# Conv taps of two chunks moved into an earlier block of VectorE's work

**Profiler page.** One profiled execution on the slowest core, in us unless ns is written; L12 is line 12 of the kernel. 1 busy time (PEld: TensorE's weight loads), 2 busy tenths in 40 slices (PEclk: granted clock), 3 DMA queues, 4 the chain that ended last, 5 costly groups with the idle time before them and its releaser, 6 DMA issues. The chain is left out here.

```text
span 2607.4 us, 37427 instructions
## 1 busy us (share of the span) xinstructions
PE 2229.6 (86%) x14085; PEld 2044.7 (78%) x14102; DVE 1338.9 (51%) x2216; ACT 596.2 (23%) x1066; POOL 801.2 (31%) x591
## 2 busy tenths in 40 slices
PE   5959988967289998666667879699999999999997
PEld 5829988932079998555445679698999999999997
DVE  5089998079959992395677454433111111111123
ACT  4152212223031211132233331222210111111112
POOL 4102211134011221257667412434222231222231
PEclk9988998989599999886688999899999999999999
DMA  5001112223032221467877434411111111111112
GB/s 178 21 17 50 47 45 89 84 72 75 1 126 90 92 66 41 163 212 265 279 222 229 136 129 139 157 48 40 41 40 53 44 36 53 41 46 43 49 32 93
DMA packets 229221, 240.04 MB, mean 92 GB/s; under 512 B 37011, under 2 KB 192704, under 8 KB 226669
## 3 DMA queue, kind: packets, MB, share of 16 engines
q1 hardware_dynamic: 183723, 124.76, 16.2%
q0 software_dynamic: 23552, 70.28, 8.6%
q10 hardware_dynamic: 21834, 43.55, 4.5%
HBM read 207.91 MB, written 30.98 MB: 92 GB/s over the span
## 5 line engine op out<-in xcount | busy, mean ns | idle before, releaser
L387 PE MATMUL banks<-ffn_in_hi,ffn_w_hi 128*128 128x384 f32 (+1 forms) x1032 | 339.1, 329 | 5.3 <-POOL ffn_w_lo L402 3.8
L388 PE MATMUL banks<-ffn_in_lo,ffn_w_hi 128*128 128x384 f32 (+1 forms) x1032 | 338.8, 328 | 0.0
L389 PE MATMUL banks<-ffn_in_hi,ffn_w_lo 128*128 128x384 f32 (+1 forms) x1032 | 338.8, 328 | 0.0
L402 POOL TENSOR_TENSOR ffn_w_lo<-ffn_w_raw,ffn_w_hi 128x1024 fp32r<-128x1024 f32 (+2 forms) x84 | 180.4, 2148 | 409.1 <-ACT ffn_w_hi L201 409.1
L387 PE MATMUL banks<-halves,ffn_w_hi 128*128 128x384 f32 (+1 forms) x654 | 214.4, 328 | 22.7 <-PEq L2324 22.7
L389 PE MATMUL banks<-halves,ffn_w_lo 128*128 128x384 f32 (+1 forms) x654 | 214.3, 328 | 0.0
L388 PE MATMUL banks<-halves,ffn_w_hi 128*128 128x384 f32 (+1 forms) x654 | 214.2, 328 | 0.0
L387 PEld LDWEIGHTS banks<-ffn_in_hi,ffn_w_hi 128*128 128x128 f32 x1032 | 195.1, 189 | 6.1 <-issue 4.0
L387 PE MATMUL banks<-h_hi,second_w_hi 128*128 128x384 f32 (+1 forms) x576 | 190.6, 331 | 7.3 <-POOL second_w_lo L235 5.6
L388 PEld LDWEIGHTS banks<-ffn_in_lo,ffn_w_hi 128*128 128x128 f32 x1032 | 195.0, 189 | 0.0
L389 PEld LDWEIGHTS banks<-ffn_in_hi,ffn_w_lo 128*128 128x128 f32 x1032 | 195.0, 189 | 0.0
(11 more groups left out here) (377 smaller groups left out, 4847.5 us busy)
## 6 DMA issues: line engine op xcount, KB each, us to landing
ffn_w_raw<-in_w_ffn_in SPq DMA_DIRECT2D x44, 512.0 KB, 3.7
merge_gate<-gate_spill_dram SPq DMA_DIRECT2D x24, 544.0 KB, 3.9
first_w_raw<-in_w_in SPq DMA_DIRECT2D x24, 512.0 KB, 3.8
second_w_raw<-in_w_in SPq DMA_DIRECT2D x24, 512.0 KB, 3.8
ffn_w_raw<-in_w_ffn_out SPq DMA_DIRECT2D x24, 384.0 KB, 3.3
gate_spill_dram<-second_out ACTq DMA_DIRECT2D x16, 544.0 KB, 2.7
room<-q_spill_dram ACTq DMA_DIRECT2D x8, 1024.0 KB, 6.9
q_spread<-q_spill_dram ACTq DMA_DIRECT2D x8, 1024.0 KB, 6.6
```

What stands on the lines that cost most here:

```text
L387: nc.tensor.matmul(out, self.w_hi[:, s, k, :], g.hi[:, k, a:a + w], start=(k == 0), stop=False)
L388: nc.tensor.matmul(out, self.w_hi[:, s, k, :], g.lo[:, k, a:a + w], start=False, stop=False)
L389: mm = nc.tensor.matmul(out, self.w_lo[:, s, k, :], g.hi[:, k, a:a + w], start=False, stop=(k == g.kc - 1))
L402: self.m.nc.gpsimd.tensor_tensor(self.w_lo[:, s, 0:g.kc, :], self.raw[:, s, 0:g.kc, :], self.w_hi[:, s, 0:g.kc, :], ALU.subtract).then_inc ...
```

**Starting point.**

| | before |
|---|---|
| median of 3 runs | 2603.65 us (2603.33 to 2607.54) |
| profiled execution | 2609.0 us, span 2607.4 us |
| mean granted TensorE clock | 0.928 |
| PE busy | 2229.6 us (86%) |
| DVE busy | 1338.9 us (51%) |
| ACT busy | 596.2 us (23%) |
| POOL busy | 801.2 us (31%) |

**Task.**

```python
z = rmsnorm(x, g_mix) @ w_in            # split into GLU input, q, k, v, indexer q/k/w, memory q, gates
u = ga * sigmoid(gb)
u_ext = concat([history, u])            # 30 rows of history: zeros (prompt) or cache_conv (sample)
c = silu(layernorm(depthwise_conv(u_ext, w_dw) + b_dw))
branch_a = c @ w_conv_out
# branch B: sparse attention; each query keeps the top 256 causal keys by an indexer score
# branch C: attention into 256 memory tokens
x = x + (gated sum of the branches) @ w_out ; x = x + SwiGLU(rmsnorm(x)) ; final rmsnorm
```

**Patch.** The taps become a function that takes the chunks to be computed. VectorE calls it for chunks 0 and 1 at the end of its work in the block of the first products, behind the selection, once `u`, its zeroed head, the samples' history and the taps' weights are ready; the block of the sample scores keeps chunks 2 and 3.

```diff
+def conv_taps(nc, m, dve, tap, chunks):
+
+    for k in range(CW):
+        for i, c in enumerate(chunks):
+            if k >= 1:
+                dve.wait_ge(tap, 2 * ((k - 1) * len(chunks) + i + 1))
+            for dst, src in ((m.cT[:, c, 0:SEQ], m.u[:, c, k:k + SEQ]),
+                             (m.cT[:, c, SEQ:NT].rearrange("p (s t) -> p s t", s=NSEQ), m.us[:, c, :, k:k + TDEC])):
+                if k == 0:
+                    nc.vector.tensor_scalar(dst, src, m.wdw[:, c, 0:1], m.bdw_sb[:, c:c + 1],
+                                            ALU.mult, ALU.add).then_inc(tap, 1)
+                else:
+                    nc.vector.scalar_tensor_tensor(out=dst, in0=src, scalar=m.wdw[:, c, k:k + 1], in1=dst,
+                                                   op0=ALU.mult, op1=ALU.add).then_inc(tap, 1)
+    dve.wait_ge(tap, 2 * CW * len(chunks))
...
@@ stage_first_products
-        s_set, s_loop = m.sem("sel_setup"), m.sem("sel_loop")
+        s_set, s_loop, early_tap = m.sem("sel_setup"), m.sem("sel_loop"), m.sem("conv_early_taps")
...
+                dve.wait_ge(s_te, 3)
+                dve.wait_ge(s_u, KC + 1)
+                dve.wait_ge(s_zero, 1)
+                conv_taps(nc, m, dve, early_tap, range(2))
...
@@ stage_sample_score
                 nc.vector.memset(score[0:64, HALF:SW], NEG).then_inc(s_end, 1)
-                for k in range(CW):
-                    for c in range(KC):
-                        if k >= 1:
-                            dve.wait_ge(tap, 2 * ((k - 1) * KC + c + 1))
...
-                dve.wait_ge(tap, 2 * CW * KC)
+                conv_taps(nc, m, dve, tap, range(2, KC))
                 dve.wait_ge(s_ws, NSTEP + NPAIR)
```

**Effect.** Run time went down by 1.4%.

| | before | after |
|---|---|---|
| median | 2604.09 us (2603.33 to 2607.54) | 2568.3 us (2563.64 to 2573.16) |
| ratio, 95% interval | | 0.9862, [0.9846, 0.9877] |
| profiled execution | 2609.0 us, span 2607.4 us | 2566.2 us, span 2564.6 us |
| mean granted TensorE clock | 0.928 | 0.934 |
| DVE busy | 1338.9 us | 1351.7 us |

The kernel is 35.8 us faster. The forecast was 2556 us, and the range ended at 2566: about 12 us of the expected 48 did not come.

What follows compares the result with a forecast made beforehand. Blocks between barriers each cost what their last engine needs: TensorE in the first products, VectorE in the sample scores. 2603.65 - 46.7 (taps moved off the path) - 1 (clock) = 2556 us, range 2548 to 2566.

Steps and rivals of the forecast that it cites:

- The block of the sample scores ends with TensorE, 46.7 us earlier: Sample scores: VectorE's taps end at 626.1, ahead of TensorE at 664.9, taking 46.7 us off the path.
- Two chunks cost 85.5 us behind the selection, so the first block keeps its length: First products: taps at 0.696 us each, put behind 447.9, end at about 533.5; the block still ends at 540.6.
- they keep their pace beside TensorE and GpSimd's DMA work: Sample scores: the taps' pace there was taken to speak against a slowdown of the moved taps.
- Taking turns between two chunks instead of four: Moved taps: two other operations still lie between a tap and the one it waits for; no stall expected.
- They end 7 us before the block does: First products: moved taps end at about 533.5, some 7 us before the present block ends.
- The clock gives back 1 us: Block after the sample scores: TensorE comes from work, not idleness at half clock; 1 to 3 us possible, 1 counted.
- The rival of the prediction: First products: tap pairs take 2.3 us instead of 1.39, block grows some 50 us, about 2607 us; chance of slower 0.02.

Runs made afterwards that it cites:

- the second trace of the changed kernel: The changed kernel measured once more with no edit: 2575.9 us median, ratio 0.9878 against the kernel before.

**Why the prediction was right in its direction and wrong in its size.**

**The main cause of the measured outcome.** The kernel became 35.8 us faster, by two things of opposite sign. In the block of the sample scores VectorE had been last by 46.7 us; with half of its taps moved out, TensorE is last and the block takes 124.8 us instead of 171.0. In the block of the first products the moved taps take 98.8 us instead of the 85.5 that as many take in the other block, because six GpSimd subtractions there hold VectorE up by 2.2 us each; the taps overrun TensorE's end and the block ends 7.5 us later. With GpSimd's subtraction of the gate slabs replaced by a write without reads, the taps took 83.6 us for the later 120, as in the other block, and the kernel took 2560.2 us; the same replacement in the kernel before changed nothing (2605.47 against 2604.28 us).

**"The block of the sample scores ends with TensorE, 46.7 us earlier": right.** Measured 46.2 us. This is read from the two ends in one stage, TensorE's last product at 664.9 and VectorE's last tap at 711.6, and needed no model.

**"Two chunks cost 85.5 us behind the selection, so the first block keeps its length": the step that failed.** The pace of 0.696 us per tap was measured where GpSimd only issues DMAs, and was carried to a block where GpSimd subtracts weight slabs. I took "they keep their pace beside TensorE and GpSimd's DMA work" as evidence; TensorE indeed costs them nothing, but that GpSimd work was of another kind. Measured: 96.9 us for the 120 later taps instead of 83.6. With the subtractions doubled it was 110.2, so each costs 2.2 us, and with a GpSimd that only writes it was 83.6. VectorE's last tap and not TensorE's last product then ended the block, which cost 7.5 us. Taking turns between two chunks instead of four cost nothing, as forecast: where no subtraction was beside them, the two chunks took 85.5 us.

The Trainium skill's page "SBUF — State Buffer", section "Who interferes with whom", says that a VectorE instruction with two SBUF inputs contends with a GpSimd instruction that reads SBUF, and not with one that only writes it. The runs agree with both halves: a tap reads the shifted `u` and the running sum, two tensors in SBUF, and 2.2 us were lost per subtraction, nothing per memset of 0.95 us. By the same page of the Trainium skill, in its "Summary: rules for kernel authors", the one of the two that comes second blocks fully until the first has finished. The trace agrees: a tap of 64 columns went from 0.27 to 2.50 us beside a subtraction of 2.39, and the subtractions grew from 2.39 to about 3.1 by the rest of the large tap that was under way when they started (one from 455.81 to 459.00, with the large tap ending at 456.58).

**The trace before held the warning.** The selection shares the block with the same subtractions, and one of its smallest operations shows it (durations in ns min/median/max in the kernel before):

```profile
L1316 DVE TENSOR_TENSOR sel_cand<-sel_bound,sel_bit x31: 166/166/2261, 196.1 to 403.8; 128x6 int32<-128x6 int32 x31
...
316.55 2.26 DVE L1316 TENSOR_TENSOR sel_cand<-sel_bound,sel_bit 128x6 int32<-128x6 int32 x1 [0.39 <-DVE sel_bound L1326]
...
316.40 2.39 POOL L402 TENSOR_TENSOR first_w_lo<-first_w_raw,first_w_hi 128x1024 fp32r<-128x1024 f32 x1 [6.41 <-ACT first_w_hi L201]
```

Its median is 166 ns, its largest 2261, and the mean that the group's row shows is 413. The same work on 6 columns took over 13 times as long, and that one stands beside a subtraction: it starts 0.15 us behind it and ends with it at 318.8. Six subtractions stood in GpSimd's timeline in the stretch where the taps were to go: 6 x 2.1 us, taken from that row, would have made the taps 98 us and their end about 546, some 5 us behind the opening of the next block, and the forecast about 2562 with the clock's 1 us left out.

**"They end 7 us before the block does": right by the numbers, too thin for what it carried.** The whole forecast for the first block hung on a margin of 7 us, read from one execution. Some 1.5 of them were never free, as that much passes between VectorE's last tap and the opening of the next block (548.10 to 549.57 after the change). The end of the selection isn't fixed: over the seven traces with subtractions beside it, it took from 248.0 us (444.78 - 196.8) to 257.4 us (454.02 - 196.6), and 234.7 us with GpSimd only writing in the whole block. The difference is VectorE operations that took longer beside subtractions: taken one by one against the run with GpSimd only writing, the 540 operations of the selection are longer by 15.4 us together in the kernel before, and by 15.4 and 20.8 in the two traces of the changed kernel, depending on which operations a subtraction meets. Before the change that lay in 92.7 us of idle time. After it, the end of the taps is the end of the block, and a late selection is paid: the two profiled executions of the changed kernel, with the taps starting at 449.31 and 454.02, took 2566.2 and 2577.79 us. The starts account for 4.7 us of these 11.6; almost all of the rest arises in the stages of the attention.

**"The clock gives back 1 us": wrong.** These are the first 10 us of the block of the second products, in the kernel after and then in the kernel before (PE, PEld, DVE, ACT and POOL busy, then the granted clock, the DMA share and GB/s):

```profile
676.00:686.00 10.00, 9.05 (x24) 5.27 (x24) 3.27 (x4) 0.00 (x0) 0.24 (x1) 0.85 0.32 107
```

```profile
713.00:723.00 10.00, 9.75 (x23) 5.86 (x24) 2.47 (x2) 0.00 (x0) 0.24 (x1) 0.72 0.31 104
```

TensorE does meet this block at a higher granted clock, 0.85 on average over these 10 us instead of 0.72; in the kernel before it came from an idle stretch at 0.50, the level of 1.2 GHz. But from the first page-table load of that block to its first large product it is 16.0 us after and 15.8 before, as TensorE there waits for GpSimd's low part, and that for ScalarE and the weights' load (the first large product, after and then before):

```profile
691.96 0.69 PE L387 MATMUL banks<-h_hi,second_w_hi 128*128 128x384 f32 x1 [6.88 <-POOL second_w_lo L235]
```

```profile
729.02 0.69 PE L387 MATMUL banks<-h_hi,second_w_hi 128*128 128x384 f32 x1 [5.58 <-POOL second_w_lo L235]
```

It was a credit without a row that showed TensorE as the one waited for.

**The sum.** For the profiled pair, the next stage starts 37.2 us earlier (713.2 to 676.0): 46.2 gained in the second block, 7.5 lost by the overrun of the first, 1.5 lost to a later end of TensorE there. The spans differ by 42.8 us; the other 5.6 arise in the attention stages. They aren't put down to the change: the profiled execution before took 2609.0 us, 4.9 above its median, and in the second trace of the changed kernel what lies behind the two blocks took 1.5 us longer than in the trace before, instead of 5.6 less. Over all eight traces, with and without moved taps, that part took 1893.1 and 1894.2 us in the two without and from 1885.4 to 1895.7 in the six with them, so a small gain there can't be told from the spread. Why these stages vary stays open. The medians differ by 35.8 us. Of the 47.7 us that were forecast, the trace lacks 10.5: 7.5 for the overrun, 1.5 for TensorE's later end, 1 for the clock and 0.5 in the second block.

**The rival of the prediction** was that the moved taps run far below their pace and make the first block 50 us longer. It named the right engine, GpSimd with its low parts, and was too coarse: a pair of taps took 98.8 / 62 = 1.59 us on average, not 2.3. Between "no slowing" and "slower than before" the middle case was missing, and the likeliest time lay there.

**The consequence for the change.** One chunk moved instead of two took 2562.33 us, with single times from 2561.08 to 2563.79, where the eight single times with two chunks run from 2563.64 to 2577.79. It gives back 3.4 us in the second block and keeps the first block as it was, with 34.8 us of idle time left to take up the delays by subtractions and a late selection. In the traces the block of the second products opens at 670.8 us with one chunk moved, and at 676.0 and 680.5 with two.

**What to carry to other kernels.**

Carry a duration to another stage only after asking what the engines beside it do there: here a stream of VectorE operations with two inputs in SBUF took its own time plus 2.2 us for each GpSimd subtraction of 2.39 us beside it. A largest duration far above the median, in the row of a tiny operation, is where such delays show in the trace one already has. And when work is moved into idle time, leave a margin as wide as the spread of what stands ahead of it; moving half as much gave at least as much here as moving all that seemed to fit.

**What was not expected of the hardware.**

- A subtraction of 128x1024 on GpSimd (2.39 us) delays a VectorE operation with two SBUF inputs by 2.2 us and ends later itself, after 3.0 to 3.3 us (3.5 where it is the second of two), as it waits for the tap under way; a memset of the same size (0.95 us) delays it by nothing.
- A first tap, which reads one tensor and two numbers per partition, was held up by about as much (four of them took 4.07 us instead of 1.98).
- TensorE at full rate, ScalarE's copies and the weight loads beside it cost the same taps nothing: 83.61 us against 83.59 in the other block.
